# Gathering u rows eight rounds ahead of v rows instead of sixteen, in a hybrid encoder block

## The chip, the cores and the metric

The kernel runs on one Trainium2 chip, on all 8 of its cores (cores 0 to 3 are one die, 4 to 7 the other). The cores don't talk to each other: each computes 64 of the 512 tokens of the output. The metric is device time in microseconds (us) of the slowest core. A profile is one execution; its span is the time from the first to the last recorded instruction of a core.

## The reference

One layer, batch 1, 512 tokens, width 2048, all float32:

```python
h = x + hybrid_mixer(rms_norm(x, norm1_g), ...)       # gated linear attention and dilated attention
n = rms_norm(h, norm2_g)
# PEER: each token picks 16 experts of 16384 in each of 8 heads (top-k of two sets of 128 keys)
a   = gelu(einsum('td,thkd->thk', n, expert_u[experts]))
wgt = gates * a
out = rms_norm(h + einsum('thk,thkd->td', wgt, expert_v[experts]), final_norm_g)
```

For each token that is 8 x 16 = 128 expert choices; each fetches one row of 2048 floats (8 KB) of `expert_u`, whose dot product with the token gives the weight, and one of `expert_v`, which is added with this weight. A core has 64 tokens, so it fetches 64 x 128 = 8192 rows of each table, 64 MB of `u` and 64 MB of `v`.

## The kernel before

**Two parts.** The first part (the mixer and the query projection, loop over `NTILES` weight tiles) streams 1 MB tiles from memory into buffers on SyncE's DMA queue and multiplies them on TensorE. The second part, which the change is about, is the expert layer. It is cut into `ROUNDS` = 64 rounds. One round handles one expert choice for each of 128 partitions: 64 tokens times two heads. Rounds 16b to 16b+15 are the 16 choices of head pair b (`HEAD_BLOCKS` = 4, `TOPK` = 16); I call them block b.

**One round's steps.**
- GpSimd (POOL), L487 to L492: for every entry of the list `GATHERS`, in list order, it waits until the expert numbers are known (`s_experts`, in units of eight rounds), waits until the buffer is free (`place_free`, L409), and issues one indirect DMA of 128 rows of 8 KB (1 MB) from `peer_u` or `peer_v` (L491).
- VectorE (DVE), L1595 to L1616: for the 16 `u` entries of a block it waits for each gather and takes the dot products with one instruction over 128x2048 (L1607), in place; that frees the buffer (`s_dot`). After the 16th, ScalarE (ACT) takes the gelu of all 16 (L697), VectorE multiplies with the gates (L1612) and spreads the weights into a block-diagonal stationary operand (L1615), which announces `s_spread`.
- TensorE (PE), L1145 to L1160: at the first `v` entry of a block it waits for `s_spread`; then for each `v` gather it waits until it has landed and does four f32 matmuls of 128x64 by 128x512 (L1157), eight records in the profile, that add into PSUM; that frees the buffer (`s_v_round`).

So no `v` row of block b can be used, and its buffer can't be freed, before all 16 `u` gathers of block b have landed and their dots are taken.

**The list.** Before, `GATHERS` is u0 to u15, then v0, u16, v1, u17, and so on to v47, u63, and then v48 to v63: 128 entries (numbered 0 to 127 below). Entry 111 is u63.

**Buffers.** A buffer ("slot") is 128 x 2048 floats. There are `RING` = 9 in `ring`, four in `ring_more`, and seven in `late` that are freed when the first part is over (`FREE_AFTER`); two of the seven are used once only, so 18 go round. Which slot a load takes is decided when the program is built: `all_places` walks the list of loads and gives each the slot that `freed_at` says comes free first. `freed_at` is a model of the order of release, in units of entries; it touches no time at run time, but POOL waits in order, so a slot that comes free later than modelled holds up all gathers behind it.

**The end.** When v63 is added, ScalarE takes the squares of both halves (L708), TensorE folds them, and the last RMS norm is scaled and written out (L1621 to L1626, L712, L714).

Of the kernel before, what the change touches and what calls it, by code (L numbers as in the profile page):

```python
# [41 lines left out]
NKEYS, PEER_HEADS, TOPK = 128, 8, 16  # L42
# [16 lines left out]
NTILES = len(ORDER)  # L59
# [31 lines left out]
ROUNDS = HEAD_BLOCKS * TOPK  # L91
H_BANKS, ATT_BANKS = (0, 1), (2, 3)
N2_BANKS = (6, 7, 0, 1)

GATHERS = [("u", r) for r in range(TOPK)]
for _r in range(ROUNDS - TOPK):
    GATHERS += [("v", _r), ("u", _r + TOPK)]
GATHERS += [("v", _r) for _r in range(ROUNDS - TOPK, ROUNDS)]


C_IDN, C_FOLD = 0, P
# [49 lines left out]
FIRST_GATHER = len(LOADS)  # L151
# [14 lines left out]
def freed_at(n):  # L166

    if n >= FIRST_GATHER:
        return NTILES + n - FIRST_GATHER
    what, m = LOADS[n]  # L170
    if what == "x":
        return m + 0.2
    return m - 0.5 if m in SPLIT else m


def all_places():

    free, found = [(-1, p) for p in range(RING)] + [(m, p) for p, m in FREE_AFTER.items()], []
    for n in range(FIRST_GATHER + len(GATHERS)):
        earliest = min(free)  # L180
        free.remove(earliest)
        found.append(earliest[1])
        if found[-1] < FIRST_ONCE:
            free.append((freed_at(n), found[-1]))
    return found
# [40 lines left out]
def layer(nc, x_first, x_t, x_tok, x_own, weights, gate_w, peer_u, peer_v, sub_keys, table, gate_up, gate_mask, gate_add, scan_mask, dist, count,  # L226
          gain_f, out):
    with ExitStack() as ctx:
# [176 lines left out]
        def place_free(eng, n):  # L405
# [16 lines left out]
            else:  # L422
                what, r = GATHERS[last - FIRST_GATHER]
                eng.wait_ge(s_dot if what == "u" else s_v_round, r + 1)
# [26 lines left out]
        def _(pool):  # L451
# [34 lines left out]

            for g, (what, r) in enumerate(GATHERS):  # L487
                n = FIRST_GATHER + g
# [228 lines left out]
        def _(pe):  # L717
# [427 lines left out]

            for g, (what, r) in enumerate(GATHERS):
                if what != "v":
# [613 lines left out]
```

## Time and profile before

| what | before |
|---|---|
| median of 3 runs | 773.96 us (771.23, 773.96, 821.42) |
| the profiled execution's own time | 767.1 us |
| its span (core 0, the slowest) | 765.4 us (all cores 761.6 to 765.4) |
| PE busy | 564.0 us (74%) |
| DVE busy | 357.0 us (47%) |
| POOL busy | 195.2 us (26%) |
| GpSimd's gather queue (q0) | 137.37 MB, 53.1% of the 16 DMA engines' time over the span |

The span is the profiled core's; the run's own time is 1.7 us longer. "DMA" is the mean busy share of the core's 16 DMA engines. The clock column is TensorE's granted clock, where 1.00 is 2.4 GHz and 0.50 is 1.2 GHz. A DMA that GpSimd issues shows as a short POOL instruction at its issue; where it lands shows only in who waited for it. The second part of the kernel begins with the first gather at 353.52 us, and takes the rest of the span.

### The profile page before, as it was taken

How to read it: one execution, taken by the hardware profiler on the slowest of the kernel's cores; microseconds unless marked ns; L12 is line 12 of the kernel's file. 1: busy time of each engine (PE TensorE's matmuls, PEld its weight loads, DVE VectorE, ACT ScalarE, POOL GpSimd, SP SyncE). 2: the span in 40 equal slices, each digit the busy share in tenths (PEclk: the TensorE clock that was granted, in tenths of full speed). 3: DMA queues.
4: the chain of work that ended last, by engine and by line, in shares of the span. 5: the costliest groups of instructions: out<-in, count | busy, mean ns of one | idle time of the engine just before them, and what ended most of it. 6: DMA issues, size and time to landing. Idle time of an engine off the chain costs nothing.

```text
span 765.4 us, 6742 instructions; the slowest of 8 cores (761.6 to 765.4 us)
## 1 busy us (share of the span) xinstructions
PE 564.0 (74%) x2642; PEld 304.4 (40%) x2642; DVE 357.0 (47%) x592; ACT 142.1 (19%) x187; POOL 195.2 (26%) x163
## 2 busy tenths in 40 slices
PE   5999999999999999997951265544555555556565
PEld 4875666777787869534420011101111011111111
DVE  3985675343134432454399994343333433333101
ACT  4846463331224211011200000000000000000101
POOL 0110011000000000003355748643445434433000
PEclk9999999999999999998985597668565766555899
DMA  8997666989787679997999999999999999999995
GB/s 262 341 336 257 212 192 202 319 278 294 241 289 221 221 239 338 338 340 259 318 338 345 336 331 337 337 340 344 328 341 343 337 338 335 336 345 343 322 341 205
DMA packets 32722, 231.85 MB, mean 303 GB/s; under 512 B 3681, under 2 KB 3825, under 8 KB 5041
## 3 DMA queue, kind: packets, MB, share of 16 engines
q0 software_dynamic: 19152, 137.37, 53.1%
q1 hardware_dynamic: 13250, 93.61, 37.6%
q8 instruction: 21, 0.34, 0.2%
q10 hardware_dynamic: 288, 0.43, 0.2%
q14 instruction: 11, 0.09, 0.0%
HBM read 230.87 MB, written 0.52 MB: 302 GB/s over the span
## 4 chain that ended last, share of the span: by engine, by line
PE 48%; DVE 18%; another core or an unknown queue 16%; DMA 11%; issue 4%; ACT 2%; POOL 1%; DVEq 0%; SPq 0%; POOLq 0%; ACTq 0%
PE psum L796 8%; DMA late<-peer_u,vbuf 6%; DVE late L1607 5%; DVE ring L1607 5%; PE psum L1157 5%; PE psum L736 3%; PE psum L818 3%; PE psum L768 3%; DMA ring<-peer_v,vbuf 3%; PE psum L738 3%; PE psum L737 3%; PE psum L769 3%; PE psum L770 3%; DVE ring_more L1607 3%
## 5 line engine op out<-in xcount | busy, mean ns | idle before, releaser
L1157 PE MATMUL psum<-ring,late 128*64 128x512 f32 x328 | 122.3, 891 | 121.8 <-DMA ring<-peer_v,vbuf 83.7
L1157 PEld LDWEIGHTS psum<-ring,late 128*64 128x64 f32 x328 | 27.0, 182 | 217.6 <-DMA ring<-peer_v,vbuf 132.6
L1607 DVE SCALAR_TENSOR_TENSOR late<-late 128x2048 f32<-128x2048 f32 x27 | 61.7, 2290 | 69.7 <-DMA late<-peer_u,vbuf 69.7
L491 POOL DMA_INDIRECT ring<-peer_v,vbuf x41 | 70.1, 1710 | 89.4 <-PE psum L1157 60.3
L1178 DVE TENSOR_TENSOR w_parts<-ring,w_parts 128x2048 fp32r<-128x2048 f32 x23 | 52.7, 2292 | 56.9 <-ACT w_parts L503 56.8
L1607 DVE SCALAR_TENSOR_TENSOR ring<-ring,late 128x2048 f32<-128x2048 f32 x23 | 52.6, 2293 | 51.4 <-DMA ring<-peer_u,vbuf 51.4
L1157 PE MATMUL psum<-ring_more,late 128*64 128x512 f32 x112 | 38.2, 819 | 26.9 <-DMA ring_more<-peer_v,vbuf 26.9
L697 ACT ACTIVATE vbuf<-vbuf 128x16 f32<-128x16 f32 x4 | 0.9, 216 | 288.8 <-DVE late L1607 263.1
L503 ACT CAST w_parts<-ring 128x2048 fp32r<-128x2048 f32 x24 | 45.6, 1900 | 42.7 <-PE psum L753 17.7
L736 PE MATMUL psum<-act,w_parts 128*128 128x512 f32 (+1 forms) x128 | 49.2, 384 | 0.0
L738 PE MATMUL psum<-act,w_parts 128*128 128x512 f32 (+1 forms) x128 | 46.5, 364 | 0.0
L737 PE MATMUL psum<-act,w_parts 128*128 128x512 f32 (+1 forms) x128 | 46.4, 362 | 0.0
L1607 DVE SCALAR_TENSOR_TENSOR ring_more<-ring_more,late 128x2048 f32<-128x2048 f32 x14 | 31.9, 2289 | 30.0 <-DMA ring_more<-peer_u,vbuf 30.0
L768 PE MATMUL psum<-w_parts,act 128*128 128x512 f32 x96 | 39.2, 409 | 8.1 <-DVE w_parts L1292 8.1
L1157 PE MATMUL psum<-late 128*64 128x512 f32 x72 | 24.5, 816 | 21.7 <-DMA late<-peer_v,vbuf 16.5
L769 PE MATMUL psum<-w_parts,act 128*128 128x512 f32 x96 | 38.4, 400 | 0.0
L770 PE MATMUL psum<-w_parts,act 128*128 128x512 f32 x96 | 38.3, 399 | 0.0
L491 POOL DMA_INDIRECT late<-peer_u,vbuf x27 | 32.6, 1206 | 21.8 <-PE psum L796 10.3
L491 POOL DMA_INDIRECT ring<-peer_u,vbuf x23 | 25.4, 1106 | 43.7 <-PE psum L796 25.1
L796 PE MATMUL psum<-ring,own_x 128*64 128x512 f32 x160 | 36.5, 598 | 0.0
L1157 PEld LDWEIGHTS psum<-ring_more,late 128*64 128x64 f32 x112 | 8.8, 173 | 58.1 <-DMA ring_more<-peer_v,vbuf 44.6
L468 POOL TENSOR_SCALAR_AFFINE_SELECT work<-work 64x64 f32<-64x64 f32 x16 | 6.4, 434 | 88.2 <-ACT work L556 88.2
(249 smaller groups left out, 907.9 us busy)
## 6 DMA issues: line engine op xcount, KB each, us to landing
ring<-weights SPq DMA_DIRECT2D x68, 1024.0 KB, 10.9
late<-weights SPq DMA_DIRECT2D x7, 1024.0 KB, 12.1
ring<-x_tok SPq DMA_DIRECT2D x4, 1024.0 KB, 9.8
ring_more<-weights SPq DMA_DIRECT2D x4, 1024.0 KB, 17.1
ring<-x_t SPq DMA_DIRECT2D x3, 1024.0 KB, 18.6
ring<-weights SPq DMA_DIRECT2D x2, 512.0 KB, 9.0
ring<-gate_w SPq DMA_DIRECT2D x1, 1024.0 KB, 26.4
late<-sub_keys POOLq DMA_DIRECT2D x1, 1024.0 KB, 11.9
```

Source lines behind the costliest of these rows:

```text
L491: pool.indirect_dma_start(buffer(n), None, peer_u if what == "u" else peer_v, bass.IndirectOffsetOnAxis(experts[:, r:r + 1], 0)).then_inc( ...
L503: nc.scalar.copy(w_hi[:, w % 2], buffer(n)).then_inc(s_w_hi, 1)
L736: nc.tensor.matmul(o, hi[:, k], act_hi[:, k, 0:tokens], start=(k == 0), stop=False)
L737: nc.tensor.matmul(o, lo[:, k], act_hi[:, k, 0:tokens], start=False, stop=False)
L738: last = nc.tensor.matmul(o, hi[:, k], act_lo[:, k, 0:tokens], start=False, stop=(k == KD - 1))
L768: nc.tensor.matmul(psum[:, s], x_hi, hi[:, i], start=(k == 0), stop=False)
L769: nc.tensor.matmul(psum[:, s], x_hi, lo[:, i], start=False, stop=False)
L770: last = nc.tensor.matmul(psum[:, s], x_lo, hi[:, i], start=False, stop=(k == KD - 1))
L796: last = nc.tensor.matmul(psum[OWN * half:OWN * (half + 1), bank], tokens(QUARTER * features + i), tile_in[:, i], start=(first and i < 2), ...
L1157: last = nc.tensor.matmul(psum[OWN * e:OWN * (e + 1), H_BANKS[i]], spread[:, b % 2, k], v_rows[:, BLOCK * c:BLOCK * (c + 1)], start=False, ...
L1178: nc.vector.tensor_tensor(w_lo[:, w % 2], buffer(turn_of(m)), w_hi[:, w % 2].bitcast(F32), ALU.subtract).then_inc(s_w_lo, 1)
L1607: nc.vector.scalar_tensor_tensor(out=row, in0=row, scalar=1.0, in1=n2, op0=ALU.mult, op1=ALU.mult, accum_out=dots[:, r:r + 1]).then_inc(s_ ...
```

## The change

The list of gathers starts with 8 `u` entries instead of 16, and the model of when slots come free is told that a `v` slot is not freed before the last `u` of its block:

```diff
-GATHERS = [("u", r) for r in range(TOPK)]
-for _r in range(ROUNDS - TOPK):
-    GATHERS += [("v", _r), ("u", _r + TOPK)]
-GATHERS += [("v", _r) for _r in range(ROUNDS - TOPK, ROUNDS)]
+AHEAD = TOPK // 2
+GATHERS = [("u", r) for r in range(AHEAD)]
+for _r in range(ROUNDS - AHEAD):
+    GATHERS += [("v", _r), ("u", _r + AHEAD)]
+GATHERS += [("v", _r) for _r in range(ROUNDS - AHEAD, ROUNDS)]
@@
     if n >= FIRST_GATHER:
-        return NTILES + n - FIRST_GATHER
+        what, r = GATHERS[n - FIRST_GATHER]
+        last = r if what == "u" else TOPK * (r // TOPK + 1) - 1
+        return NTILES + max(n - FIRST_GATHER, GATHERS.index(("u", last)) + (what == "v") * (r % TOPK + 2) / TOPK)
```

The new list is u0 to u7, then v0, u8, v1, u9, and so on to v55, u63, and then v56 to v63. Entry 119 is u63. Each gather is the same DMA of the same rows, and their number, 128, is the same; no instruction of VectorE, ScalarE or TensorE is added, removed or reordered on its own engine, as these walk the `u` entries and the `v` entries each in order of rounds. The waits in the program are the same kinds; which slot each gather takes differs.

## Rows read from the trace of the kernel before

**Rows 1.** The page, its 40 slices of 19.1 us each.
```profile
PE   5999999999999999997951265544555555556565
...
PEclk9999999999999999998985597668565766555899
DMA  8997666989787679997999999999999999999995
GB/s 262 341 336 257 212 192 202 319 278 294 241 289 221 221 239 338 338 340 259 318 338 345 336 331 337 337 340 344 328 341 343 337 338 335 336 345 343 322 341 205
```

**Rows 2.** Stretches: length, busy PE, PEld, DVE, ACT, POOL, then clock, DMA share, GB/s.
```profile
350.00:355.00 5.00, 5.00 (x38) 2.65 (x40) 4.32 (x25) 0.20 (x1) 1.17 (x2) 0.66 0.46 169
355.00:360.00 5.00, 2.84 (x35) 1.85 (x31) 4.32 (x18) 0.69 (x1) 3.78 (x5) 1.00 0.77 218
400.00:420.00 20.00, 4.58 (x16) 1.32 (x15) 18.76 (x37) 1.78 (x3) 9.47 (x6) 0.50 1.00 342
380.00:700.00 320.00, 160.51 (x448) 37.92 (x446) 168.16 (x236) 7.78 (x16) 163.71 (x114) 0.66 0.99 338
705.00:757.00 52.00, 35.01 (x128) 8.45 (x124) 3.70 (x4) 2.66 (x5) 0.94 (x1) 0.90 0.98 328
```

**Rows 3.** POOL timeline: start, length, line, gather, then idle before and its releaser.
```profile
353.52 0.99 POOL L491 DMA_INDIRECT ring<-peer_u,vbuf  x1 [22.95 <-PE psum L796]
...
361.10 0.94 POOL L491 DMA_INDIRECT ring_more<-peer_u,vbuf  x1 [0.30 <-issue]
367.01 0.94 POOL L491 DMA_INDIRECT late<-peer_u,vbuf  x1 [4.97 <-PE psum L796]
...
399.44 0.94 POOL L491 DMA_INDIRECT late<-peer_u,vbuf  x1 [0.30 <-DVE vbuf L1341]
409.69 2.25 POOL L491 DMA_INDIRECT ring<-peer_v,vbuf  x1 [9.31 <-DVE ring L1607]
...
439.49 0.94 POOL L491 DMA_INDIRECT ring<-peer_v,vbuf  x1 [3.71 <-PE psum L1157]
448.84 2.25 POOL L491 DMA_INDIRECT ring<-peer_u,vbuf  x1 [8.41 <-DVE ring L1607]
...
705.10 0.94 POOL L491 DMA_INDIRECT late<-peer_v,vbuf  x1 [0.33 <-issue]
```

**Rows 4.** Timeline of VectorE, same columns: dots of rounds 31 and 63, and spreading.
```profile
509.58 2.29 DVE L1607 SCALAR_TENSOR_TENSOR late<-late 128x2048 f32<-128x2048 f32 x1 [4.42 <-DMA late<-peer_u,vbuf]
...
707.86 2.29 DVE L1607 SCALAR_TENSOR_TENSOR late<-late 128x2048 f32<-128x2048 f32 x1 [3.90 <-DMA late<-peer_u,vbuf]
...
710.65 1.23 DVE L1615 TENSOR_TENSOR late<-const,vbuf 128x1024 f32<-128x1024 f32 x1
```

**Rows 5.** Timeline of TensorE, same columns: L1157, eight records are a round.
```profile
435.02 9.00 PE L1157 MATMUL psum<-ring,late 128*64 128x512 f32 x32 [30.44 <-DVE late L1615]
...
711.94 3.63 PE L1157 MATMUL psum<-ring,late 128*64 128x512 f32 x8 [3.79 <-DVE late L1615]
715.39 1.89 PE L1157 MATMUL psum<-ring_more,late 128*64 128x512 f32 x8
...
730.70 2.79 PE L1157 MATMUL psum<-ring_more,late 128*64 128x512 f32 x8 [0.49 <-DMA ring_more<-peer_v,vbuf]
...
757.54 1.94 PE L1157 MATMUL psum<-late 128*64 128x512 f32 x8 [0.50 <-DMA late<-peer_v,vbuf]
```

**Rows 6.** The same timeline of core 7, the first four rounds of block 0.
```profile
427.84 10.28 PE L1157 MATMUL psum<-ring,late 128*64 128x512 f32 x32 [30.44 <-DVE late L1615]
```

**Rows 7.** The source line L491: time from a gather's issue to its landing.
```profile
DMA to landing us min/median/max: 10.9/51.4/53.9
```

**Rows 8.** A stretch of dense matmuls on core 5, columns as in group 2.
```profile
100.00:200.00 100.00, 100.00 (x577) 71.40 (x576) 46.66 (x79) 33.18 (x41) 6.67 (x14) 1.00 0.83 254
```

**Rows 9.** Timeline of ScalarE at the end.
```profile
758.67 0.60 ACT L708 ACTIVATE work<-psum 128x512 f32<-128x512 f32 x1 [45.78 <-PE psum L1157]
...
762.28 0.35 ACTq L714 DMA_DIRECT2D out<-work  x1
```

## The prediction

> **What bounds the kernel now.** I started with the 40 slices of the page [rows 1]. From the 20th slice (from 363 us) on, the DMA row reads 9 in every slice but the last and the GB/s row 318 to 345, while the PE row is down to 1 to 6 from the 21st on. So the expert layer is bound by transfers. The windows say it more sharply: from 380 to 700 us DMA share is 0.99 at 338 GB/s, with PE busy half of the time, VectorE half, POOL half [rows 2]. Next the timeline of POOL, to see what sets the moment of issue. The first gather goes out at 353.52 us; from then on POOL mostly waits for a slot, not for expert numbers: gather 7 waits 4.97 us for a weight tile of TensorE, gather 22 for 9.31 us and gather 35 for 8.41 us for VectorE [rows 3]. Those waits don't show in the DMA share: it is 1.00 from 400 to 420 us, around the longest of them [rows 2]. The queue is deep, with a median of 51.4 us from issue to landing [rows 7], so issues can slip by tens of us unnoticed. Idle DMA shows only at 350 to 360 us (shares 0.46 and 0.77, so 2.7 + 1.2 = 3.9 us), ahead of all this.
>
> The rate of landing comes from VectorE's timeline. The dots of u31 (entry 47 of the list) and u63 (entry 111) both start when their data lands, at 509.58 and 707.86 us [rows 4]: 198.28 us / 64 entries = 3.10 us each. The last `v` row, entry 127, is used at 757.54 us after a wait for its DMA [rows 5]: (757.54 - 707.86) / 16 = 3.10 again. The same rate from one end to the other is what a saturated queue looks like.
>
> Last, what comes after the last landing: TensorE's round takes 1.94 us, to 759.48 us, then 765.4 - 759.48 = 5.9 us of norm and output [rows 5, 9]. Before it, TensorE keeps pace with the landings: rounds 48 to 63 start at 711.94 us and end at 759.48 us, 47.5 us for 16 rounds [rows 5], and 16 landings take 49.7 us.
>
> **The change part by part.**
>
> *The number of bytes and of gathers* stays, so the landing of entry 127 stays at 757.5 us if DMA stays busy. Nothing is removed from the queue.
>
> *The start.* The first eight entries are the same. Entry 8 becomes v0, which needs only the first eight expert numbers, where it was u8, which needs the second eight. A gain would need POOL to wait for these. It waits for TensorE to free weight slots instead (gather 7 at 367.01 us [rows 3]), and these slots come free at the same times. I take 0; the bounds are 0 and the 3.9 us of idle DMA as a gain.
>
> *The slots.* This is the added cost inside. Rows v16b to v16b+7 now land before u16b+15, and hold 8 of the 18 slots until block b's weights exist. 10 slots are left to circulate, which is 10 x 3.10 = 31 us of lead from issue to landing, where 18 x 3.10 = 56 us were there before (51.4 seen [rows 7]). POOL issues in order, so all later gathers, `u` and `v` alike, stand behind a held slot. The new `freed_at` lets a gather take such a slot only after the last `u` of the block, so I followed the list by hand: entry 33 takes the slot of u15, entry 34 the slot of v0, and so on; at the end entry 127 takes the slot of u61 (entry 115), so it is issued about 12 x 3.10 - 2.3 = 35 us ahead of its landing. Is 31 us enough? Gather 22 of before was issued at 409.69 us; its landing by the rate is 509.58 - 25 x 3.10 = 432.1 us, 22 us later, and DMA share was 1.00 [rows 2, 3]. The shortest lead of all is 10.9 us [rows 7]. So 31 us lies well above what kept the queue full: cost 0. Bounds: 0, and the case where it is not enough (below).
>
> *Blocks 0 to 2.* u16b+15 is entry 8 later, 25 us, than before, except that in block 0 VectorE's routing was the later of the two; I put its weights at 439 instead of 435 us. TensorE then has eight landed rows in hand, works them off at the 1.9 us of a round [rows 5] while `v` rows arrive one in 6.2 us, and is through in 8 x 1.94 / (1 - 1.94 / 6.2) = 23 us of the 99 us of a block. The spreading of block b+2 waits for the `v` rounds of block b, long done. Behind VectorE's wait for the gelu stand the next dots, 0.4 us as before. Cover: the saturated queue. Cost 0; without the cover each block would pay its own 23 us.
>
> *Block 3, the end.* Here nothing follows that hides it. u63 is entry 119: it lands at 757.54 - 8 x 3.10 = 732.7 us instead of 707.9. From landing to TensorE's first round it took 711.94 - 707.86 = 4.1 us (dot, gelu, gates, spreading [rows 4, 5]), so v48 starts at 736.8 us, with v48 to v56 landed and seven rows still to come. TensorE now has 16 rounds in front of it and is slower than the landings only in sum: it is TensorE, no longer DMA, that ends last. The price of 16 rounds without waits: the first four of a fresh block took 9.00 us on core 0 and 10.28 us on core 7 [rows 5, 6]; I take 9.0, the profiled core. The other twelve at 1.94 us (full clock, 2.4 GHz) make 23.3. Together 32.3 us, to 769.1 us. v63 then lies ready for some 10 us before its turn. Against 759.48 that is +9.6 us. The 5.9 us behind stay. Bounds for the burst: 16 x 1.89 = 30.2 us (+7.5 us) and 16 x 3.63 us, the price of a round that meets TensorE at 1.2 GHz [rows 5], = 58.1 us (+35 us).
>
> **Sum.** 0 + 0 + 0 + 9.6 us: span 765.4 to 775.0, the profiled execution's own time 767.1 to 776.7 us. That execution was quicker than the median shown (773.96) by 6.9 us, and the lowest of the three was 771.23. The middle of these undisturbed three (767.1, 771.23, 773.96) is 771.2, and 9.6 us on it is 781. On the median itself it would be 783.6. I say **782 us**, slower by 1.2%. A difference under about 2% is what a measurement of this kernel can't tell from none.
>
> **The rivals.**
>
> *TensorE's clock falls in the burst (slower).* All eight cores start their burst after some 50 us with hardly any matmul. For it: 711.94 us, a round of 3.63 us after only 3.79 us idle, and 2.79 us at 730.70 even in the middle [rows 5]. Against it: 1.89 us directly behind the 3.63, and a granted clock of 1.00 (2.4 GHz) through 100 us of dense matmuls on core 5 [rows 8], and 9 tenths or more on core 0 through the first part [rows 1]. At 1.2 GHz for all of it: +35 us, 806 us; for five more rounds than the first, 5 x 1.7 = 8.5 us more, 790 us. Chance 0.08, half of it at over 2%. The Trainium skill, page "TensorE: Matmul & The Clock Gate", section "Seeing it yourself", states that a peak-current limit takes a die to 1.95 GHz when three or more of its cores run dense matmuls; by that, an estimate, the twelve fast rounds would take 28.7 us and the change cost some 15. The trace disagrees: every core runs the same dense first part, and core 5 shows 1.00 there [rows 8].
>
> *The held slots starve DMA (slower).* It decides from a need of more than the 31 us of lead that 10 slots give. If full rate took 34 us of lead, then while eight slots are held, for about 16 entries of each block, a gather would land every 34 / 10 = 3.4 instead of 3.10 us: 4 x 16 x 0.3 = 19 us, with the end 29 us: 800 us. The place is POOL's wait at L491 for L1157, with DMA share under 0.95 behind it. For it: 53.9 us is the highest lead and 51.4 the median, so little has been seen under that in the steady part [rows 7]. Against it: the two long stalls with share 1.00 [rows 2, 3]. Chance 0.08.
>
> *A shallower queue is served faster (faster).* Ten gathers in flight instead of 17, and `u` and `v` from two tables in another mix. The point at which it decides: 128 x (3.10 - x) = 9.6, x = 3.03 us. Below that the kernel is faster than before. For it: the GB/s row reaches 345 in two slices where its mean is 338 [rows 1, 2], so some room exists. At 345 instead of 338 GB/s over all 128 gathers, 128 x 0.063 = 8 us back, 774 us; at 3.0 us a gather, 12.8 back, 768 us, faster by 0.4%. Against it: the rate was the same 3.10 us with a full queue and in the last 50 us, when it ran empty. Chance 0.05. The Trainium skill, page "DMA: Bandwidth & Descriptors", section "Specifications", gives about 358 GB/s per core as the limit of memory; at that, an estimate, a gather is 2.93 us and the change would end at 760 us. The trace has stayed at 338 [rows 2].
>
> *It moves nothing (same).* The burst is hidden anyway, because u63 lands earlier than its place in the list says, or TensorE takes a round in under 1.9 us. DMA ends at 757.5 us, and TensorE would have to do 16 rounds in 22.7 us, 1.42 us a round, below any seen. Or u63 overtakes others in the queue by several entries, each worth 3.1 us. Result 772 to 776. Chance 0.08.
>
> **How the numbers follow.** Forecast 0.71, its own range 776 to 788 (burst 30 to 34 us, start 0 to -4, and which of the undisturbed runs the median falls on, 767 to 774 before). Rivals 0.08, 0.08, 0.05, 0.08. Range with 8 in 10: 772 to 791. Over 2% slower means over 789.4: half of the clock rival, nearly all of the starving one, and 0.03 of the forecast's upper end: 0.14. Over 2% faster, under 758.5, needs the memory's full rate: 0.02. Within 2%: 0.84.
>
> **What would show it.** Right: the last dot starts near 733 us; VectorE idle behind it; TensorE's rounds 48 to 63 back to back from about 737 us, without a wait for DMA; the chain of waits ends in L1157 in one piece of some 32 us; DMA share falls to 0 from 758 us, before TensorE ends; bursts of eight rounds at about 439, 538 and 638 us; DMA share 0.99 between 380 and 750 us. Wrong: shares under 0.97 there, with POOL idle for L1157 (starving); rounds over 2.2 us beyond the fourth of the last burst (clock); landings under 3.03 us (faster queue); the last dot well before 730 us (order).

## The result: 1.0% slower

| | before | after |
|---|---|---|
| median of 6 runs | 771.85 us | 779.85 us |
| the profiled execution's own time | 767.1 us | 779.71 us |
| its span | 765.4 us (core 0) | 778.0 us (core 1) |
| all cores' spans | 761.6 to 765.4 | 774.0 to 778.0 |
| PE busy | 564.0 us | 515.5 us |

The ratio is 1.0097, with a 95% interval of 1.0084 to 1.0111: 7.5 us slower, less than 2%, but clear of noise. (In some executions of every kernel here two or more cores run some 20 us late or more; the medians above are over all six runs, the ratio and every comparison below leave such executions out, and the kernel with `u` two rounds ahead, which had no others, is read on its undisturbed cores.) The forecast was +9.6 us and 782 us. The two profiled spans differ by 12.6 us, more than the kernels do: the profile of before is of the fastest of its executions, and the experiments below take up the rest.

The page, 40 slices of 19.4 us, against [rows 1]:

```profile
PE   5999999999999999987940395001941009430087
...
PEclk9999999999999999997965595555975558955589
DMA  9998766999989799999999999999999999999991
GB/s 261 328 338 257 229 183 183 321 290 294 251 258 255 184 273 330 336 337 270 323 332 335 331 337 335 330 337 329 337 334 332 331 327 332 333 337 341 337 342 70
```

TensorE's row is no longer an even 4 to 6 but has four humps, the last at the very end, with stretches of 0 to 1 between them, and the DMA row is still 9 up to the slice before the last. What was spread evenly now comes in bursts, one for each block. One of them, of block 1, in the timeline of TensorE (start, length, line, operation, idle before and its releaser):

```profile
540.94 3.68 PE L1160 MATMUL psum<-ring,late 128*64 128x512 f32 x8 [53.71 <-DVE late L1618]
544.41 3.93 PE L1160 MATMUL psum<-ring_more,late 128*64 128x512 f32 x16
...
560.19 3.60 PE L1160 MATMUL psum<-late 128*64 128x512 f32 x16
565.47 1.94 PE L1160 MATMUL psum<-ring_more,late 128*64 128x512 f32 x8 [1.68 <-DMA ring_more<-peer_v,vbuf]
```

It waited 53.71 us for the spreading (L1618 is L1615 of before), and then ran to 563.8 us without a wait for DMA: the rows that had waited, and those that landed meanwhile. These are the 23 us of the prediction.

The windows of core 1 (columns as in [rows 2], the clock is the third number from the end):

```profile
380.00:700.00 320.00, 122.62 (x466) 35.99 (x462) 158.23 (x232) 7.78 (x16) 142.54 (x111) 0.66 0.99 333
...
720.00:740.00 20.00, 0.00 (x0) 0.00 (x0) 8.12 (x7) 0.00 (x0) 1.87 (x2) 0.50 0.99 338
740.00:760.00 20.00, 17.68 (x74) 5.74 (x76) 1.96 (x4) 2.66 (x5) 0.00 (x0) 0.84 0.99 341
760.00:775.00 15.00, 12.65 (x62) 4.17 (x56) 2.16 (x5) 2.30 (x6) 0.00 (x0) 1.00 0.06 23
```

DMA share 0.99 over the whole stretch in which slots are held, and down to 0.06 after 760 us, while TensorE is still busy for 12.65 of 15 us. The end itself, first the chain of waits (start, length, what), then the last dot and the spreading on VectorE, the last block on TensorE and the output:

```profile
734.25 3.98 another core or an unknown queue
...
738.29 2.18 issue
...
741.05 1.24 DVE late L1618
...
742.33 29.74 PE psum L1160 x128
```

```profile
738.25 2.29 DVE L1610 SCALAR_TENSOR_TENSOR late<-late 128x2048 f32<-128x2048 f32 x1 [4.00 <-DMA late<-peer_u,vbuf]
...
741.05 1.22 DVE L1618 TENSOR_TENSOR late<-const,vbuf 128x1024 f32<-128x1024 f32 x1
```

```profile
742.33 5.68 PE L1160 MATMUL psum<-ring,late 128*64 128x512 f32 x16 [52.74 <-DVE late L1618]
747.84 3.60 PE L1160 MATMUL psum<-late 128*64 128x512 f32 x16
...
765.01 7.03 PE L1160 MATMUL psum<-ring,late 128*64 128x512 f32 x32
```

```profile
774.85 0.35 ACTq L717 DMA_DIRECT2D out<-work  x1
```

The last dot starts when u63 lands, at 738.25 us, 4.1 us later TensorE begins, and then all 128 records of 16 rounds stand in the chain as one piece of 29.74 us, without one wait for DMA. The 5.9 us of norm and output after it are as before. In [rows 5] the same 16 rounds had a wait for DMA between nearly every two.

The time from issue to landing (all gathers of core 1), against [rows 7]:

```profile
DMA to landing us min/median/max: 12.8/34.3/52.9
```

The median lead, the time from a gather's issue to its landing, fell from 51.4 to 34.3 us, and the DMA share stayed at 0.99. The share alone doesn't show that this cost nothing: in this profile it is 0.99 at 333 GB/s, in the one of before 0.99 at 338 [rows 2]. So the experiments go by the time from one landing to the next.

### The profile page after: what moved, and what is told of

It reads as the page before. It is cut to its first block, busy times and chain, and to the rows that moved or that the text cites. A ratio compares the mean times of both kernels' runs of the same rounds, so it can differ in the third digit from the quotient of the medians.

```text
span 778.0 us, 6742 instructions; the slowest of 8 cores (774.0 to 778.0 us)
## 1 busy us (share of the span) xinstructions
PE 515.5 (66%) x2642; PEld 299.9 (39%) x2642; DVE 357.4 (46%) x592; ACT 142.2 (18%) x187; POOL 175.7 (23%) x163
## 4 chain that ended last, share of the span: by engine, by line
PE 53%; DMA 24%; DVE 9%; issue 5%; another core or an unknown queue 4%; POOL 2%; ACT 2%; SPq 0%; DVEq 0%; POOLq 0%; ACTq 0%
PE psum L1160 12%; DMA ring_more<-peer_u,vbuf 9%; PE psum L799 7%; DMA ring<-peer_u,vbuf 6%; DMA late<-peer_u,vbuf 6%; PE psum L739 3%; PE psum L821 3%; PE psum L741 3%; PE psum L740 3%; PE psum L771 3%; PE psum L772 2%; PE psum L773 2%; DMA ring<-x_t 2%; PE psum L810 2%
## 5 line engine op out<-in xcount | busy, mean ns | idle before, releaser
L1160 PE MATMUL psum<-ring,late 128*64 128x512 f32 x264 | 76.4, 728 | 217.9 <-DVE late L1618 196.5
L1160 PEld LDWEIGHTS psum<-ring,late 128*64 128x64 f32 x264 | 20.6, 161 | 271.4 <-DVE late L1618 203.1
L1610 DVE SCALAR_TENSOR_TENSOR ring<-ring,late 128x2048 f32<-128x2048 f32 x30 | 68.6, 2290 | 91.3 <-DMA ring<-peer_u,vbuf 91.3
L1610 DVE SCALAR_TENSOR_TENSOR late<-late 128x2048 f32<-128x2048 f32 x20 | 45.7, 2290 | 45.3 <-DMA late<-peer_u,vbuf 45.3
L494 POOL DMA_INDIRECT ring<-peer_v,vbuf x33 | 49.5, 1500 | 70.1 <-DVE ring L1610 35.5
L494 POOL DMA_INDIRECT ring<-peer_u,vbuf x30 | 33.1, 1104 | 67.2 <-DVE ring L1610 33.1
L1160 PE MATMUL psum<-late 128*64 128x512 f32 x128 | 33.1, 653 | 6.2 <-DMA late<-peer_v,vbuf 6.2
L1160 PE MATMUL psum<-ring_more,late 128*64 128x512 f32 x120 | 30.6, 645 | 6.4 <-DMA ring_more<-peer_v,vbuf 6.4
L494 POOL DMA_INDIRECT late<-peer_u,vbuf x20 | 23.5, 1177 | 18.9 <-PE psum L799 8.2
L739 PEld LDWEIGHTS psum<-act,w_parts 128*128 128x128 f32 x128 | 24.1, 188 | 7.4 <-issue 4.8
```

Source lines behind the costliest of these rows:

```text
L494: pool.indirect_dma_start(buffer(n), None, peer_u if what == "u" else peer_v, bass.IndirectOffsetOnAxis(experts[:, r:r + 1], 0)).then_inc( ...
L739: nc.tensor.matmul(o, hi[:, k], act_hi[:, k, 0:tokens], start=(k == 0), stop=False)
L1160: last = nc.tensor.matmul(psum[OWN * e:OWN * (e + 1), H_BANKS[i]], spread[:, b % 2, k], v_rows[:, BLOCK * c:BLOCK * (c + 1)], start=False, ...
L1610: nc.vector.scalar_tensor_tensor(out=row, in0=row, scalar=1.0, in1=n2, op0=ALU.mult, op1=ALU.mult, accum_out=dots[:, r:r + 1]).then_inc(s_ ...
```

## The experiments

Two theories were set against each other. **The end**: all of the loss is TensorE's last 16 rounds, which can begin only 4.1 us after u63 lands, with eight landings left instead of sixteen. **The rate**: the held slots make each landing slower. The two first profiles seemed to speak for the second: over the last 32 entries before u63 a gather landed every 3.10 us before and every 3.14 after (means of eight cores), which over 112 entries would be 4 us, half of the loss. Ratios below are against the kernel before in the same sessions, 764.7 to 767.3 us; where no interval is given, there were only one to four runs to compare on a side, and I give the times.

### The kernel before, profiled again

No edit.

> The kernel before, unchanged, for a second profile. In its first profile a gather landed every 3.10 us over the last 32 entries before u63 (mean of eight cores) and in that of the changed kernel every 3.14. If the gap is between executions and not the kernels (theory 'the end'), this profile can show 3.12 to 3.14 us and a time of 771 to 772 us. If the held slots slow the landings (theory 'the rate'), it shows 3.10 again.

Measured: 764.72, 766.37 and 767.21 us; landings every 3.095 us. By what I had expected, this spoke for the rate and not for the end. It settles nothing by itself, as the changed kernel was not profiled beside it. The times are quicker than the 771 us of the result's runs, so sessions differ by more than half the effect. The profile is one half of the next comparison.

### The changed kernel, profiled again

No edit; it ran in the session after that of the profile above, on the same chip.

> The changed kernel, unchanged, for a second profile beside these. Ratio 1.008 to 1.011. Theory 'the end': TensorE's last 16 rounds take 29 to 30.5 us from the first to the last, and u63 lands 8 entries ahead of the last; the rate of landing is within 0.02 us of that of the kernel before when profiled on the same day.

Measured: 773.23 and 773.63 us beside 765.41, 765.76 and 766.17 of the kernel before, ratio 1.010. Landings every 3.094 us (means of eight cores over the same 32 entries), where the kernel before had 3.095. So the 3.14 was not a property of the change. At equal rates the two profiles differ by 7.3 us (773.63 - 766.37), as the runs of the result do (7.5). Last dot and last block here:

```profile
732.64 2.29 DVE L1610 SCALAR_TENSOR_TENSOR late<-late 128x2048 f32<-128x2048 f32 x1 [3.65 <-DMA late<-peer_u,vbuf]
```

```profile
736.72 5.41 PE L1160 MATMUL psum<-ring,late 128*64 128x512 f32 x16 [52.72 <-DVE late L1618]
741.96 3.60 PE L1160 MATMUL psum<-late 128*64 128x512 f32 x16
745.40 3.60 PE L1160 MATMUL psum<-ring_more,late 128*64 128x512 f32 x16
...
759.13 7.03 PE L1160 MATMUL psum<-ring,late 128*64 128x512 f32 x32
```

The sum with this profile: 4.1 + 29.5 us from u63's landing to the end of the last round, less eight landings of 3.10 and a last round of 1.94: 33.6 - 26.7 = +6.9 us.

### The same list up to v39, then u gathered ahead

```diff
-for _r in range(ROUNDS - AHEAD):
-    GATHERS += [("v", _r), ("u", _r + AHEAD)]
-GATHERS += [("v", _r) for _r in range(ROUNDS - AHEAD, ROUNDS)]
+for _r in range(ROUNDS - 3 * AHEAD):
+    GATHERS += [("v", _r), ("u", _r + AHEAD)]
+for _r in range(AHEAD):
+    GATHERS += [("v", ROUNDS - 3 * AHEAD + _r), ("u", ROUNDS - 2 * AHEAD + 2 * _r), ("u", ROUNDS - 2 * AHEAD + 2 * _r + 1)]
+GATHERS += [("v", _r) for _r in range(ROUNDS - 2 * AHEAD, ROUNDS)]
```

> The changed order with u eight ahead up to v39, then two u for each v until u63, so that the list ends as before: u63 is entry 111 and v48 to v63 follow. Slots are still held in blocks 0 to 2. Theory 'the end' (TensorE's 16 rounds after u63 end last, 29.7 us instead of the 32.3 forecast): all of the +7.5 us goes, ratio to before 0.998 to 1.002. Theory 'the rate' (held slots make each landing slower): three of four blocks still hold eight slots, so some three quarters of the loss stay, ratio 1.004 to 1.008.

Measured: 764.97 and 766.27 us, nothing left of the loss, though blocks 0 to 2 hold their slots as in the changed kernel. The burst of block 2, and the first and the last round of block 3, on core 0:

```profile
634.59 7.52 PE L1162 MATMUL psum<-ring,late 128*64 128x512 f32 x24 [53.30 <-DVE late L1620]
...
709.60 3.68 PE L1162 MATMUL psum<-ring_more,late 128*64 128x512 f32 x8 [6.60 <-DVE late L1620]
...
753.45 1.94 PE L1162 MATMUL psum<-ring,late 128*64 128x512 f32 x8 [0.76 <-DMA ring<-peer_v,vbuf]
```

This is the cleanest verdict for the end: three of four bursts are free, the last costs all of it.

### u twelve, four and two rounds ahead

```diff
-AHEAD = TOPK // 2
+AHEAD = 12
```

(and 4, and 2)

> u twelve rounds ahead: u63 is entry 115, twelve v gathers follow it, four v rows of each block are held. Theory 'the end': 4.1 + 29.7 us of TensorE after u63 lands, against 12 x 3.12 + 1.9 = 39.3 us of landings and the last round, so DMA ends last again: ratio 0.999 to 1.002. Theory 'the rate' with half of the slots held as long: +2 to +4 us, ratio 1.003 to 1.005.

Measured: 765.06, 765.31, 765.81 and 766.07 us, no loss. TensorE's last block starts at

```profile
723.06 5.93 PE L1160 MATMUL psum<-ring,late 128*64 128x512 f32 x16 [27.88 <-DVE late L1618]
```

and without waits would take to 723.06 + 29.5 = 752.6 us, some 3 us before v63 lands. It follows the landings again.

> u four rounds ahead: u63 is entry 123, twelve v rows of each block are held, and 6 slots are left to circulate, a lead of 6 x 3.12 = 19 us. Theory 'the end': 33.8 - 4 x 3.12 - 1.9 = +19.4 us, ratio 1.024 to 1.027, with DMA share still 0.98 to 0.99 up to the end. Theory 'the rate': landings clearly slower than 3.14 us, 10 us or more on top, ratio over 1.037.

Measured: 785.82 and 786.12 us, +20.2 us, ratio 1.026 (forecast by the end: +19.4). Windows, and the first and last piece of the last block:

```profile
380.00:700.00 320.00, 105.23 (x462) 34.50 (x458) 155.47 (x227) 7.78 (x16) 138.81 (x110) 0.66 0.99 339
700.00:750.00 50.00, 1.15 (x4) 0.53 (x6) 19.80 (x18) 2.66 (x5) 5.63 (x6) 0.50 0.99 342
```

```profile
748.85 3.68 PE L1160 MATMUL psum<-late 128*64 128x512 f32 x8 [69.64 <-DVE late L1618]
...
776.61 1.88 PE L1160 MATMUL psum<-late 128*64 128x512 f32 x8
```

Share 0.99 at 339 to 342 GB/s with six slots in circulation, landings every 3.098 us.

> u two rounds ahead: u63 is entry 125, 14 v rows of each block are held, 4 slots circulate. If landings stayed at 3.10 us the end alone gives 33.8 - 2 x 3.10 - 1.9 = +25.7 us, ratio 1.034. But a slot's way round is now the issue, at least 10.9 us to landing, and 2.3 us of dot: 13.2 / 4 = 3.3 us a gather at best, and some entries wait for each other, for some 28 entries a block: DMA share under 0.97, 4 x 28 x 0.2 to 0.6 = 22 to 67 us more, ratio 1.06 to 1.12. A ratio of 1.03 to 1.04 would say that even 4 slots keep the queue full.

It is read on cores 4 to 7 of the profiled execution (812.33 us): spans of 786.4 to 790.3 us, where the kernel before has 761 to 765. That is +26 us, what the end alone gives. My +22 to +67 us on top did not come. Core 5, its leads and its windows:

```profile
DMA to landing us min/median/max: 8.2/22.7/37.2
```

```profile
380.00:700.00 320.00, 99.39 (x432) 32.26 (x432) 148.76 (x205) 7.19 (x15) 125.22 (x106) 0.65 0.99 336
```

Four slots keep the share at 0.99, with a landing every 3.10 us (the same 32 entries of this core). A gather can land 8.2 us after its issue here, less than the 10.9 us that I took for the least, and slots of `v` rows come free quickly in the bursts. Where starving begins, no run reached.

### The new list with the old model of release

```diff
-        what, r = GATHERS[n - FIRST_GATHER]
-        last = r if what == "u" else TOPK * (r // TOPK + 1) - 1
-        return NTILES + max(n - FIRST_GATHER, GATHERS.index(("u", last)) + (what == "v") * (r % TOPK + 2) / TOPK)
+        return NTILES + n - FIRST_GATHER
```

> The new list with the old model of when slots come free, in plain order of the list. The gather that takes the slot of v16b is then entry 26 + 32b. It can be issued only when v16b is used, some 8 us after u of entry 23 + 32b lands, and needs at least 10.9 us to land, so three to four entries of landing time are lost in each block, 9 to 12 us: DMA share falls below 0.95 once a block, ratio 1.035 to 1.055. Both theories expect this; if instead the ratio stays at 1.010, the second part of the change does nothing and a lead of 11 to 20 us is enough.

Measured: 794.8 to 796.37 us, +30 us, ratio 1.040. POOL and the windows around the end of block 1 (core 0):

```profile
549.32 0.94 POOL L492 DMA_INDIRECT ring<-peer_v,vbuf  x1 [52.74 <-PE psum L1158]
```

```profile
530.00:540.00 10.00, 0.00 (x0) 0.00 (x0) 3.40 (x4) 0.00 (x0) 0.00 (x0) 0.50 1.00 344
540.00:550.00 10.00, 5.14 (x16) 1.52 (x18) 6.00 (x6) 0.22 (x1) 0.68 (x1) 0.55 0.47 172
550.00:560.00 10.00, 10.00 (x50) 3.36 (x48) 0.00 (x0) 0.00 (x0) 7.56 (x9) 1.00 0.72 220
560.00:570.00 10.00, 6.03 (x30) 1.68 (x24) 4.60 (x4) 0.00 (x0) 8.17 (x7) 0.98 1.00 317
```

POOL stood still for 52.74 us at one slot (that of v16, held until TensorE's first round of the block), the queue ran dry, and the DMA share fell to 0.47 and 0.72: 8 us lost in this block (10 x 0.53 + 10 x 0.28), where I had expected 9 to 12. On this core the dot of u63 starts at 754.32 us, some 23 us late, which is three such blocks; the end adds its own 7. So starving as a mechanism is real. Down to four circulating slots it is not their number that brings it but one held slot at the wrong place in the order. The second part of the change is what keeps its first part cheap. (With the list of before, both models give each gather the same slot, so the second part alone is no change at all.)

### Weights after every eight dots

The list of the changed kernel, with the three waits and the three small steps done per half block. The model of release is told of it. With it every gather takes the slot that it took in the run before this one, the old model of release; 90 of the 128 differ from those of the changed kernel:

```diff
-        last = r if what == "u" else TOPK * (r // TOPK + 1) - 1
+        last = r if what == "u" else EIGHT * (r // EIGHT + 1) - 1
...
-                eng.wait_ge(s_dot, TOPK * (b + 1))
+                eng.wait_ge(s_dot, EIGHT * (h + 1))
...
-                    if what == "u" and r // TOPK == b:
+                    if what == "u" and r // EIGHT == h:
...
-                if k == 0:
-                    pe.wait_ge(s_spread, b + 1)
+                if k % EIGHT == 0:
+                    pe.wait_ge(s_spread, r // EIGHT + 1)
```

> The changed order, but gelu, weights and spreading are done after every 8 dots instead of 16, so that a v row can be used eight rounds earlier: no v row is held, and after u63 only v56 to v63 are left. Theory 'the end': DMA ends last again, ratio 0.998 to 1.002, with the first round of v56 about 4 us after u63 lands. Theory 'the rate' in its form that fewer gathers in flight or the mix of u and v slow the landings: loss stays, 1.004 or more; in its form that held slots do: it goes too.

Measured: 765.36 and 765.48 us, no loss with the very list of gathers that cost 1%, and with the list and slots that cost 30 us in the run before this one. Its last eight rounds (core 7), with a wait for DMA before nearly each of them again:

```profile
735.40 3.21 PE L1160 MATMUL psum<-late 128*64 128x512 f32 x8 [2.72 <-DVE late L1618]
738.40 2.35 PE L1160 MATMUL psum<-ring,late 128*64 128x512 f32 x8
...
756.09 1.94 PE L1160 MATMUL psum<-late 128*64 128x512 f32 x8 [0.72 <-DMA late<-peer_v,vbuf]
```

So neither the mix of `u` and `v` nor gathering `u` only eight rounds ahead costs anything by itself; the loss needs the weights of 16 to be made at once. As no slot is held here either (the median lead is back at 51.3 us), this run doesn't tell the end from held slots; the list that ends as before does.

### The last block's matmuls twice, in both kernels

```diff
                 for i in range(2):
-                    for e in range(2):
+                    for t in range(2 if b == HEAD_BLOCKS - 1 and r < ROUNDS - 1 else 1):
+                        for e in range(2):
```

The result of both then counts rounds 48 to 62 twice.

> The changed kernel with each matmul of the v rounds 48 to 62 done twice, so that the result counts these rounds twice. Nothing else moves. Theory 'the end': TensorE ends last, so the time grows by the whole of it, 15 x 1.72 to 1.8 = +26 to +27 us over the changed kernel, ratio to before 1.043 to 1.046. If the landings set the end, TensorE's work up to some 7 us would hide, and the growth would be under 20 us, ratio under 1.036.

> The kernel before with each matmul of the v rounds 48 to 62 done twice, so that the result counts these rounds twice. The same added work as in the doubled changed kernel (which grew by 25.6 us), but here v48 can start 16 entries before the last landing. Theory 'the end': 15 rounds of 3.44 us, the first at half clock some 7 us, and the last of 1.9 us, from 712 us: to about 769 us, +9 to +12 us, ratio 1.011 to 1.016. If work of TensorE in the last block costs its length wherever it lies, +26 us, ratio 1.034.

Measured, the changed kernel doubled: 798.77 us in the profiled execution and 801.09 us in another, against 773.2 to 773.6, +25 to +28 us, for 15 rounds of 1.72 us = 25.8 us. All of the added work shows. The kernel before doubled: 774.63 to 775.78 us, +9 us, ratio 1.0114 (1.0088 to 1.0140). The same added work, two thirds hidden, because it starts 16 landings ahead of the end. First and last pieces of the changed kernel (core 2), then of the one before (core 3):

```profile
734.99 9.65 PE L1161 MATMUL psum<-ring,late 128*64 128x512 f32 x32 [53.02 <-DVE late L1619]
744.47 7.03 PE L1161 MATMUL psum<-late 128*64 128x512 f32 x32
...
778.80 12.18 PE L1161 MATMUL psum<-ring,late 128*64 128x512 f32 x56
```

```profile
709.05 6.50 PE L1158 MATMUL psum<-ring,late 128*64 128x512 f32 x16 [3.33 <-DVE late L1616]
...
763.45 1.88 PE L1158 MATMUL psum<-late 128*64 128x512 f32 x8
```

## Why the prediction was right, and where its numbers were off

- **The bound** (landings at 3.10 us from one end to the other): right; the share stayed 0.99 between 380 and 700 us, and the repeated profiles gave 3.095 and 3.094. In the first profile of the changed kernel the landings were at 3.14 us, so the last dot came at 738.25 us and not near 733 as forecast; in the repeated one it came at 732.64.
- **The start, 0 us**: right. The first gather went out at 353 to 354 us in both kernels (353.52 before, 354.18 after on the profiled cores), and POOL waited for weight slots, not for expert numbers.
- **The slots, 0 us**: right, and more so than argued. The rival "held slots starve DMA" falls: six and four circulating slots kept 0.99 too. Its threshold of over 31 us of lead was far off: the median was 27 us with six slots and 23 with four. What it described was seen only where the order of slots was wrong.
- **Blocks 0 to 2, 0 us**: right; bursts at 441.0, 540.9 and 642.4 us (forecast 439, 538 and 638), and at 438.9, 537.9 and 637.5 us in the repeated profile, all free.
- **Block 3, +9.6 us**: the mechanism was right, the size too large by 2.1 us, a fifth, for one term: **the burst of 16 rounds, 32.3 us forecast, 29.7 measured** (29.1 to 30.4 over the cores of both profiles). The first four rounds took 8.9 us (742.33 to 751.27), as priced; the other twelve took 20.8 us and not 23.3. I had priced these at the 1.94 us that the record of a round shows when it stands alone. In an unbroken stream the first record of a round follows at 1.72 us: the pieces of two rounds start 3.43 us apart (741.96, then 745.40). The lower bound I gave, 16 x 1.89 = 30.2 us, was above this too. The rows of before had the number: four rounds in 9.00 us with a first one of 3.63 [rows 5] leave 5.37 / 3 = 1.79 for the others, and in the same timeline the rounds that follow start at 443.86 and 445.57 us, 1.71 apart.
- **The clock rival** falls: the first 3.7 us of the burst are at a granted 0.50 (1.2 GHz), which the price of a fresh block contains, and all eight cores show 1.00 (2.4 GHz) from 749 to 771 us. The windows of core 1, and then of core 7 on the other die:

```profile
749.00:771.00 22.00, 22.00 (x104) 7.16 (x102) 0.00 (x0) 0.00 (x0) 0.00 (x0) 1.00 0.53 185
```

```profile
749.00:771.00 22.00, 21.90 (x104) 6.88 (x98) 0.11 (x1) 0.73 (x3) 0.00 (x0) 1.00 0.46 161
```

  The Trainium skill, page "TensorE: Matmul & The Clock Gate", section "Seeing it yourself", states a lower clock, 1.95 GHz, for a die when three or more of its cores run dense matmuls. No burst of 30 us here showed it, but "the trace disagrees" of the prediction is too strong. In one profile, that of the kernel with `u` two rounds ahead, cores 2 and 3 ran the dense first part at a granted 0.81 (60 to 100 us; 0.81 x 2.4 = 1.94 GHz), while cores 0 and 1 of the same die stayed at 1.00 there; the bursts of cores 2 and 3 still took 30.7 and 29.6 us. So that clock exists in this kernel's first part, which the change leaves alone, and it was seen on two cores of a die and not on all four.
- **The faster-queue rival** falls: 3.094 against 3.095 us a gather with a median lead of 34 (35 in the second profile) instead of 51 us. The Trainium skill, page "DMA: Bandwidth & Descriptors", section "Specifications", states a limit of about 358 GB/s per core. Over 320 us the traces hold 333 to 340; one window of 10 us has 358 (core 0 of the kernel with the old model of release, 640 to 650 us).
- **The rival "it moves nothing"** falls: in the repeated profile u63 is used when its place in the list says (732.64 us, 732.7 forecast), and the 1.72 us of a round is well above the 1.42 that would have hidden the burst.
- **The time**: 782 forecast, 779.85 measured. My sum was 771.2 + 9.6 = 780.8, and the 782 was a choice 1.2 us above it. The mis-sized burst is -2.6 us. The base of 771.2 us was within 0.7 us of the later median, which is partly luck: in the sessions of the experiments the same kernel took 765 to 767.

What made the landings 3.14 us in the first profile of the changed kernel stays open; it did not return when both kernels were profiled again, on one chip. With 119 landings before u63 it is some 4 of the 5.5 us by which that profile's last dot came late.

## What to carry to other kernels

When consumers work in batches, the order of loads sets how many landings are left after the batch's last input, and only the last batch shows it: compare the time of that batch's work with the time of the landings that remain (here 4.1 + 29.5 us against 1.9 + 3.1 us for each entry left, which by this sum, an estimate, breaks even at ten; 12 left cost nothing, 8 left cost 7 us). Cutting the batches in half removed the loss with the same list of loads. Loads issued in order need slots assigned by when they really come free; how many slots there are mattered far less here than that one of them was promised too early.

## What the hardware showed

- Gathers of 1 MB that were down to four buffers in circulation, with a median of 22.7 us from issue to landing, kept the 16 DMA engines 0.99 busy at 336 GB/s; 51 us of lead bought nothing.
- A round of four f32 matmuls follows the one before it at 1.72 us in a stream, is recorded with 1.94 us when it stands alone, both at 2.4 GHz, and with 3.6 to 3.7 us at 1.2 GHz.
- After 53 to 70 us without a matmul, TensorE came back to 2.4 GHz within its first two rounds (0.50 from 742 to 746 us, 0.89 from 746 to 748, then 1.00), as it did within one round of the kernel before after 3.79 us of idling (3.63, then 1.89 us a round [rows 5]).
